# Small loads issued by GpSimd, modulation block 5 in two halves, value-weight low parts between the key-tile sums

## The edit

Three moves. (1) The six small loads leave ScalarE's queue for GpSimd's: four of them wait for the first four modulation blocks only, the two masks wait also for the near tokens and the far sums. (2) Block 5 runs in halves on VectorE: the first ahead of the far tokens, the second behind the first three operations on the gate rows and ahead of the first low parts of MK. (3) In the AK/AV stretch, block 9 goes ahead of taking block 8; `scale_ak(2)` goes behind the query operations; the 8 high parts of AV are spread on ScalarE over the squares of tiles 3 and 4, and the 8 low parts stand in two groups of four around `sum_ak(3)`, ahead of `scale_ak(3)`, where before all eight stood behind `scale_ak(3)`.

```diff
--- before.py
+++ after.py
@@ -460,6 +460,13 @@
         @block.gpsimd
         def _(pool):
             link = Links(pool, pool_link)
+            pool.wait_ge(cols_done, 4)
+            for to, name in ((mats[:, :], "mats"), (keep["pick"][:, :, :], "pick"), (cos[:, :, :, :], "cos"), (sin[:, :, :, :], "sin")):
+                pool.dma_start(to, io[name]).then_inc(small_in, 16)
+            pool.wait_ge(h_lo_near, KT)
+            pool.wait_ge(far_summed, 1)
+            for to, name in ((li, "mask_i"), (lf, "mask_f")):
+                pool.dma_start(to, io[name]).then_inc(small_in, 16)
             pool.wait_ge(w.released, IN_AT[MK] + KT)
             pool.dma_start(kT[:, :, NEAR:], io["cache_kT"]).then_inc(context_in, 16)
             pool.dma_start(v_at[:, NT, :], io["cache_v"]).then_inc(context_in, 16)
@@ -785,9 +792,6 @@
             act.wait_ge(far_summed, 1)
             link.wait(act.activation(rstd[:, NEAR:], spare[:, 0:FAR], ACT.Ln, scale=1.0 / D, bias=keep["eps"][:, 0:1]))
             act.activation(rstd[:, NEAR:], rstd[:, NEAR:], ACT.Exp, scale=-0.5).then_inc(far_rstd, 1)
-            act.wait_ge(h_lo_near, KT)
-            for to, name in ((li, "mask_i"), (lf, "mask_f"), (mats[:, :], "mats"), (cos[:, :, :, :], "cos"), (sin[:, :, :, :], "sin"), (keep["pick"][:, :, :], "pick")):
-                act.dma_start(to, io[name]).then_inc(small_in, 16)
             take_v(1)
             for k in range(KT):
                 high_far(k)
@@ -858,9 +862,11 @@
             link.wait(op)
             act.activation(rms_r, rms_r, ACT.Exp, scale=-0.5).then_inc(rms_rstd, 1)
             take_ak(0)
+            w.act(act, block_of(AV)[:2])
             square_ak(3)
+            w.act(act, block_of(AV)[2:4])
             take_ak(1)
-            w.act(act, block_of(AV))
+            w.act(act, block_of(AV)[4:])
             square_ak(4)
             take_ak(2)
             for t in range(NT):
@@ -978,13 +984,13 @@
             dve.wait_ge(h_lo_near, KT)
             dve.memset(v_ml[:, :, :, MD:HD], 1.0).then_inc(ones_set, 1)
             mod_block(4)
+            mod_block(5, range(KT // 2))
             dve.wait_ge(far_rstd, 1)
             scale_far(0)
             for k in range(KT):
                 if k + 1 < KT:
                     scale_far(k + 1)
                 low_far(k)
-            mod_block(5)
 
             dve.wait_ge(small_in, SMALL)
             dve.wait_ge(w.released, GATE_N)
@@ -992,6 +998,7 @@
             dve.scalar_tensor_tensor(out=li[:, :], in0=rows[0:RW, :], scalar=bias[0:RW], in1=li[:, :], op0=ALU.add, op1=ALU.add)
             link.wait(dve.tensor_scalar(run[:, :], rows[64:64 + RW, :], bias[64:64 + RW], None, ALU.add))
             dve.scalar_tensor_tensor(out=row_tmp, in0=run[:, :], scalar=-1.0, in1=run[:, :], op0=ALU.mult, op1=ALU.max).then_inc(soft_in, 1)
+            mod_block(5, range(KT // 2, KT))
             w.dve(dve, block_of(MK)[:GATE_N])
             dve.wait_ge(soft_out, 1)
             link.wait(dve.scalar_tensor_tensor(out=run[:, :], in0=run[:, :], scalar=0.0, in1=row_tmp, op0=ALU.min, op1=ALU.subtract))
@@ -1104,10 +1111,9 @@
             scale_ak(0)
             sum_ak(1)
             scale_ak(1)
+            mod_block(9)
             mod_take(8)
-            mod_block(9)
             sum_ak(2)
-            scale_ak(2)
 
             dve.wait_ge(rms_rstd, 1)
             dve.scalar_tensor_tensor(out=keep["qT"][:, 0, :, :].rearrange("p h n -> p (h n)"), in0=q_raw, scalar=q_gain[:, 0:1], in1=rms_r,
@@ -1117,9 +1123,11 @@
                 at = slice(AD * b, AD * b + AD)
                 dve.scalar_tensor_tensor(out=rest_queries(keep)[at, :, b * 32:b * 32 + REST], in0=late(q_raw)[at], scalar=q_gain[at, 0:1],
                                          in1=late(rms_r)[at], op0=ALU.mult, op1=ALU.mult)
+            scale_ak(2)
+            w.dve(dve, block_of(AV)[:KT // 2])
             sum_ak(3)
+            w.dve(dve, block_of(AV)[KT // 2:])
             scale_ak(3)
-            w.dve(dve, block_of(AV))
             sum_ak(4)
             scale_ak(4)
             mod_take(9)
```

## What the kernel has to compute

```python
def layer(x, cvec, attend, latent, st_f, st_b, w_mod, b_mod, norm1_g, ..., w_in, b_gate, ...):
    sh1, sc1, g1, sh2, sc2, g2 = adaln(cvec, w_mod, b_mod)      # silu(c) @ w_mod + b_mod, six parts of 1024
    h = rmsnorm(x, norm1_g) * (1 + sc1) + sh1
    out, ak, av, st_f, st_b = mixer(h, w_in, b_gate, q_g, k_g, ml_g, w_out, attend, latent, st_f, st_b)
    x = x + g1 * out
    h = rmsnorm(x, norm2_g) * (1 + sc2) + sh2
    x = x + g2 * conv_ffn(h, w_up, conv_w, conv_b, w_down)

# in mixer:
    aq, ak, av, mq, mk, mv, mo, gt = jnp.split(h @ w_in, splits, axis=-1)
    aq = rmsnorm(aq.reshape(B, T, N_ATT_HEADS, ATT_HEAD_DIM), q_g)
    ak = rmsnorm(ak.reshape(B, T, N_ATT_HEADS, ATT_HEAD_DIM), k_g)
    ...
    if latent:
        mq = axial_rope(mq)
        mk = axial_rope(mk)
    gates = gt.astype(f32) + b_gate.astype(f32)
```

## The kernel as it stood

| what | value |
|---|---|
| profiled execution, device time | 500.53 us |
| its slowest core (core 4), span of the trace | 498.7 us |
| spans of the 8 cores | 485.1 to 498.7 us |
| busy share of TensorE, VectorE, ScalarE, GpSimd | 93%, 72%, 44%, 10% |
| TensorE over 112 to 125 us | 12.42 of 13 us busy |
| TensorE over 228 to 240 us | 12 of 12 us busy, granted clock 1.00 |
| VectorE between block 4 and the far tokens | idle from 79.68 to 82.47 us |
| ScalarE's queue issues the six small loads | 81.92 to 86.1 us |
| block 5 on VectorE, then the first gate row | 95.17 to 101.6 us, 101.56 us |
| last gate product of TensorE | begins at 98.11 us |

### One profiled run, no edit

How to read it: one execution, slowest core, us unless ns; L and a number is a source line. 1 busy time by engine, 2 the same in 40 slices (tenths; PEclk the granted TensorE clock), 3 DMA queues, 4 the chain that set the end, 5 groups by cost and what they waited for, 6 DMA issues and landing times. The chain is left out here.

```text
span 498.7 us, 7466 instructions; the slowest of 8 cores (485.1 to 498.7 us)
## 1 busy us (share of the span) xinstructions
PE 463.3 (93%) x2749; PEld 390.5 (78%) x2749; DVE 358.5 (72%) x671; ACT 220.8 (44%) x386; POOL 47.7 (10%) x61
## 2 busy tenths in 40 slices
PE   0869999999999999979989998988899999999997
PEld 0325487878888998858868874767899999999997
DVE  1477494979699897566316986653887999999862
ACT  3331062451204761331012325554467777687740
POOL 0000000000001002120052401240000110111000
PEclk9888989999999999979978998999989999999999
DMA  8799837244048796444079424515947787769601
GB/s 205 267 281 337 279 117 225 93 135 161 4 166 269 277 295 216 138 149 135 0 120 166 174 74 134 184 44 158 336 153 281 250 287 255 274 227 296 238 2 50
DMA packets 27957, 92.87 MB, mean 186 GB/s; under 512 B 3076, under 2 KB 4996, under 8 KB 27920
## 3 DMA queue, kind: packets, MB, share of 16 engines
q1 hardware_dynamic: 27184, 90.54, 56.9%
q10 hardware_dynamic: 576, 1.32, 1.0%
q0 software_dynamic: 160, 0.52, 0.3%
HBM read 90.41 MB, written 1.96 MB: 185 GB/s over the span
## 5 line engine op out<-in xcount | busy, mean ns | idle before, releaser
L893 DVE SCALAR_TENSOR_TENSOR pj_mod_acc<-raw_slices,keep_csilu,pj_mod_acc 128x512 f32<-128x512 f32 x70 | 52.6, 751 | 13.5 <-DMA raw_slices<-in_stream 7.5
L294 PE MATMUL fi_acc<-fi_h,late_high_slices 128*128 128x296 f32 x192 | 51.5, 351 | 2.4 <-DVE fi_h L1919 2.4
L291 PE MATMUL fi_acc<-fi_h,late_low_slices 128*128 128x148 f32 x192 | 44.1, 237 | 0.0
L294 PEld LDWEIGHTS fi_acc<-fi_h,late_high_slices 128*128 128x128 f32 x192 | 37.2, 194 | 2.6 <-DVE fi_h L1919 2.6
L266 DVE TENSOR_TENSOR low_slices<-raw_slices,high_slices 128x512 fp32r<-128x512 f32 x58 | 36.2, 684 | 3.6 <-ACT high_slices L259 3.5
L291 PEld LDWEIGHTS fi_acc<-fi_h,late_low_slices 128*128 128x128 f32 x192 | 37.2, 196 | 0.0
L285 DVE TENSOR_TENSOR late_low_slices<-raw_slices,late_high_slices 128x1024 fp32r<-128x1024 f32 x25 | 30.1, 1219 | 8.2 <-ACT late_high_slices L278 7.8
L259 ACT ACTIVATE high_slices<-raw_slices 128x512 fp32r<-128x512 f32 x58 | 32.7, 627 | 3.4 <-DMA raw_slices<-in_stream 1.1
L294 PE MATMUL fi_acc<-fi_g,late_high_slices 128*128 128x296 f32 x120 | 30.3, 341 | 0.0
L278 ACT ACTIVATE late_high_slices<-raw_slices 128x1024 fp32r<-128x1024 f32 x25 | 26.0, 1051 | 5.2 <-PE fi_acc L294 5.2
L291 PE MATMUL fi_acc<-fi_g,late_low_slices 128*128 128x148 f32 x120 | 27.6, 232 | 0.0
(11 more groups left out here) (314 smaller groups left out, 1246.8 us busy)
## 6 DMA issues: line engine op xcount, KB each, us to landing
raw_slices<-in_stream SPq DMA_DIRECT2D x116, 512.0 KB, 5.5
more_raw_slices<-in_stream SPq DMA_DIRECT2D x35, 512.0 KB, 6.8
mx_bias<-in_bias SPq DMA_DIRECT2D x8, 384.0 KB, 3.3
tokens<-in_xT SPq DMA_DIRECT2D x4, 640.0 KB, 11.3
tokens<-in_xT SPq DMA_DIRECT2D x4, 384.0 KB, 11.4
fi_x<-in_x_own SPq DMA_DIRECT2D x1, 592.0 KB, 5.3
mx_state<-in_start SPq DMA_DIRECT2D x1, 516.0 KB, 4.6
out_new_state<-mx_state SPq DMA_DIRECT2D x1, 516.0 KB
```

The lines of the kernel that those rows point to most:

```text
L291: low = lambda: pe.matmul(out[:, 0:n], a[1], b[:, 0, :], start=False, stop=False)
L294: mm = pe.matmul(out, a[0], b, start=first, stop=last)
L893: dve.scalar_tensor_tensor(out=to, in0=raw, scalar=csilu[:, k:k + 1], in1=to, op0=ALU.mult, op1=ALU.add).then_inc(w.mod_used, 1)
```

## Forecast, written ahead of the run

The prediction took TensorE to bound the kernel. It summed 3.1 (wait at AV) + 2.9 (clock) + 0.9 (wait in MK) = 6.9 us, so 501.5 - 6.9 = 494.6, taken as 494.8 us, range 492.8 to 498.0.

## Measured

Change in run time: -1.2%.

The changed kernel takes 493.44, 495.42 and 496.24 us, median 495.4 us, against 501.4 us before (median of four executions); a further execution took 495.03 us. The ratio is 0.988, with a 95% interval of 0.985 to 0.991: 6.2 us less by the ratio (4.7 to 7.8). The profiled execution took 493.44 us; its slowest core is now core 1, with a span of 491.7 us (the other cores 481.7 to 490.3).

The account below looks back on a forecast made before the run.

Parts of the forecast that it names:

- The main cause: Start of AV: TensorE's wait of 3.06 us for VectorE's low parts would go, minus 3.1 us.
- the new place: AK/AV stretch: four low parts of AV go ahead of the sum of tile 3, ready before TensorE wants them.
- modulation block 9 starting 3 us earlier: AK/AV stretch: block 9 starts some 3 us earlier, helping the first low part be ready near 211 us.
- The clock behind the wait: Start of AV: first 15 matmuls would take 3.45 us instead of 6.38 if the clock stays up, minus 2.9 us.
- The wait inside MK: Before the third slice of MK: the 0.88 us wait would go with half of block 5 in idle time, minus 0.9 us.
- The loads on GpSimd: Small loads issued on GpSimd: free ScalarE for 4 us where TensorE waits for neither, adding nothing of their own.
- the way to end slower: Start of MK: late loads through GpSimd delay gate rows, TensorE pauses 5 us or more, 503.4 us; chance of slower 0.04.

## Afterwards

### Why the prediction was right, and where a term of it was too large

- **The prediction**: 494.8 us, in a range of 492.8 to 498.0, faster. Measured: 495.4 us, ratio 0.988 (0.985 to 0.991). The sum was 6.9 us, and 6.2 us came, with an interval of 4.7 to 7.8 us.

- **The main cause** is where VectorE makes the low parts of the value weights (block AV). Before, they stood behind the sum of key tile 3, GpSimd's root (a wait of 2.04 us) and the scaling. TensorE had nothing else to do and waited 3.06 us on every one of the eight cores, and its clock fell. With the change the wait is gone on all eight. The stretch of the change for AK and AV, put alone into the kernel before, gave a ratio of 0.990 (0.985 to 0.994); the other two moves, the small loads on GpSimd and modulation block 5 in halves, together gave 0.999 (0.995 to 1.003).

- **Why the low parts come in time.** The prediction gave two reasons, the new place and modulation block 9 starting 3 us earlier. The first suffices: with the low parts alone moved the wait was gone on all cores, the ratio was 0.991 (0.988 to 0.995), and TensorE's AV was only 0.2 us longer than with all of the change. With the whole stretch changed (block 9 earlier, the scaling of key tile 2 behind the query operations) VectorE begins the low parts 5.0 us ahead of AV; with the low parts alone moved it begins them 0.9 us ahead, and that was enough.

- **The clock behind the wait**, put at 2.9 us. It is a real price: with three products that nobody reads filling the wait, and nothing else changed, the granted clock stayed at 1.00 behind it, AV went from 31.2 to 32.7 us to 29.8 us on every core, and the kernel took 0.996 (0.992 to 1.000) of its time. But this was the step that was mis-sized. The 2.9 us are those of core 4, the one that the profile page showed and the slowest in that execution; two other cores lost as much, and five lost 1.4 to 1.6 us. The mean is 2.0 us (31.9 less 29.8). It also differs from one execution to the next: with the wait in place and only the loads and block 5 changed, AV took 31.2 to 31.4 us on all eight cores, a price of 1.4 to 1.6 us. The kernel's time cannot tell 2.0 from 2.9 us here, since its interval holds both sums; the traces do. The Trainium skill (TensorE: Matmul & The Clock Gate, "Part 1: The HAM clock gate") says that the throttled clock is the default and activity releases it, and that there are two levels, 1.2 and 2.4 GHz; the filled wait agrees with that. The same part, under "Wait — 56ns, not 53.3ns?", gives 426.7 ns for the distance of two matmuls of 512 columns at the low level and 215.7 ns at the high one. The starts here lie 0.43 us apart at the low level (the first 15 of AV in 6.38 us on core 4 before the change), which agrees, and 0.23 us apart at the high one (the next nine in 2.07 us), which is a little more, and the measurement decides.

- **The wait inside MK**, put at 0.9 us. It was there on two of the eight cores in the profile before (0.88 and 0.56 us). With half of block 5 moved into idle time it is on none, and the stretch from MK to AQ is 72.2 us on all cores, where it was 72.2 to 73.4 with a mean of 72.6. So the step holds for core 4 and is worth 0.4 us as a mean. Block 5 in halves was run only together with the loads; that it is the block rests on the trace, where VectorE was busy with block 5 until it began the gate rows at 101.56 us before, and now waits for TensorE ahead of them.

- **The loads on GpSimd** were to add nothing, and with block 5 they changed nothing that the time shows. They did not arrive late either, which was the way to end slower: the masks, read at 99 us, had landed by about 91 us. The Trainium skill (SBUF — State Buffer, "SBUF: two separate sides") warns that a load issued by GpSimd can stall behind some copies of VectorE, as GpSimd then cannot write the descriptors. Landing took 4.4 to 8.1 us for all six here, against a median of 6.0 us for the weight slices of 512 KB issued by SyncE. Whether some of that is such a stall is not shown, as the profile before has no landing times for the six; none was late.

- **What is left of the difference.** By the means over the cores the stretch from TensorE's first gate product to the end of AV fell from 212.6 to 206.9 us: 3.3 us for the wait (3.06 us idle, and 0.24 us by which the first product of AV now overlaps the last transpose in the trace), 2.0 for the clock, 0.4 for MK, 5.7 together. The 6.2 us of the ratio, with an interval of 4.7 to 7.8, agree with that, as they would with 6.9; that the forecast came within 0.6 us of the time is in part luck. Before and behind that stretch nothing moved that can be laid to the change: the first gate product came at 32.3 to 36.4 us before and 33.0 to 37.8 after, and the part from the end of AV to TensorE's last product took at most 244.6 and 244.4 us.

### What to carry to other kernels

When the busiest engine waits for work of a shared helper engine, look at what that helper does just before: a wait of its own (here 2 us for a small root on a third engine) is room for the very work that the busiest engine needs, and moving three lines gave most of this gain. Price a wait of TensorE with what its clock does behind it, and read both on all cores, since one core's price can be twice that of another. Work moved off the path gives nothing by itself: the loads and the split block together were worth 0.4 us of 501 by the traces, and nothing that the time shows.

### What the runs showed of the hardware

**The clock can cost as much as the whole change.** From the end of AV to TensorE's last product, the same program took 237.5 us on one core and over 244 us on another, in both kernels. On the fastest core the clock never fell in that part. On the slow ones it fell in several places; in the changed kernel the first is at two short waits (0.5 and 1.1 us, the second for GpSimd) at the start of the next stage. The windows of two cores of the changed kernel, core 0 and then core 1, show it:

```profile
core 0: us, PE busy (x), PEclk, DMA share, GB/s
246.00:262.00 16.00, 16.00 (x106) 1.00 0.98 192
262.00:320.00 58.00, 53.39 (x324) 1.00 0.44 128
```

```profile
core 1: us, PE busy (x), PEclk, DMA share, GB/s
246.00:262.00 16.00, 14.92 (x69) 0.68 0.93 174
262.00:320.00 58.00, 55.89 (x330) 0.97 0.46 135
```

The waits were alike on both cores; why the clock held on one and fell on the other is open. Holding there does not decide the rest: on core 0 of the kernel before, it held at these waits (1.00 over 250 to 266 us), fell later (0.63 over 298 to 312 us and 0.83 over 360 to 370 us), and the part still took 243.4 us. What happened at AV seems to bear on where it falls: in the profiles of the two kernels that idle 3.06 us ahead of AV the clock fell at the two short waits on 3 of 16 cores, in those of the four that do not on 28 of 32. The mean length of the part was much the same, 242.6 and 242.7 us against 241.6 to 243.0 us. Since the kernel's time is that of its slowest core, and each of the six profiled executions has a core that took over 244 us, the profile after still has this to win.

**GpSimd is slower while VectorE makes low parts.** In the changed kernel (core 1) GpSimd's two small operations for tile 3 run beside low parts, and those for tile 4 beside none:

```profile
212.49 0.57 POOL L476 TENSOR_SCALAR pj_ak_sum<-pj_ak_sum 128x8 f32<-128x8 f32 x1 [3.81 <-DVE pj_ak_sum L1087]
213.14 1.96 POOL L477 TENSOR_TENSOR pj_ak_sum<-pj_ak_sum,pj_half 128x8 f32<-128x8 f32 x1
216.50 0.20 POOL L476 TENSOR_SCALAR pj_ak_sum<-pj_ak_sum 128x8 f32<-128x8 f32 x1 [1.41 <-DVE pj_ak_sum L1087]
216.78 1.64 POOL L477 TENSOR_TENSOR pj_ak_sum<-pj_ak_sum,pj_half 128x8 f32<-128x8 f32 x1
```

They took 2.53 us for tile 3 and 1.84 for tile 4, while four low parts kept their 0.6 us each (2.49 us for four, 4.89 for eight before). The Trainium skill (SBUF — State Buffer, "Who interferes with whom") says that an operation of VectorE with two inputs in SBUF contends with one of GpSimd that reads SBUF, the one that comes second being blocked for the length of the other; the low part is such an operation, and the added 0.37 and 0.32 us, each less than one low part, agree. The other way round the trace shows no block: the low parts that came while GpSimd's second operation ran were not lengthened. It cost TensorE nothing here: VectorE needed the root only after the fourth low part and waited 0.32 us for it, and TensorE did not wait in AV.
